# A hybrid encoder layer: GpSimd leaves the keys' stage, weight subtractions move at the cross-attention's end

## The chip, the cores and the metric

One Trainium2 chip, all eight of its cores, one program on each. Every core computes 128 of the 1024 output rows and exchanges nothing with the others. The metric is the device time of one launch in microseconds (us), that of the slowest core; lower is better.

## The reference

One layer over x (1024 x 1024, float32) with memory tokens mem (256 x 1024):

```python
h = x
h = h + parallel_mixer(rmsnorm(h, norm_mix_g), w_in, ...)      # GLA heads and retention heads, then w_out
h = h + cross_attention(rmsnorm(h, norm_x_g), rmsnorm(mem, norm_mem_g), xa_w_q, xa_w_kv, xa_w_o)
h = h + square(relu(rmsnorm(h, norm_ffn_g) @ ffn_w1)) @ ffn_w2
return rmsnorm(h, final_norm_g)
```

In the mixer, the gated linear attention has a log gate for each key and token, `log_sigmoid(g_lr @ w_gate + b_gate) / 16`. Chunks of 64 tokens are summed up into a state that decays by the gates: a key of an earlier token is weighed by exp of the sum of all log gates after it. The retention heads do the same with fixed decays.

## The kernel before, in words

**Tiles and precision.** A core owns tile 0 (its 128 rows) and needs the seven 128-row tiles before it for the state; tile n is the n-th tile back. Matrices are multiplied in three passes of a reduced float32 (F32R): each operand is split into a high half (rounded by ScalarE's copy) and a low half (raw minus high, by VectorE), and the product is high x high + high x low + low x high (`three`, L1432 to L1434). So each weight unit, 128 x 2048 float32 or 1 MB, is loaded by SyncE, rounded by ScalarE (`split_to`, at L641) and subtracted by VectorE (`lo_to`, L1019 for the input projection's units in four parts with a gain, L1022 for the others in one) before TensorE multiplies with it. The units are numbered in the order in which TensorE uses them: 2 to 11 are the input projection, 28 to 31 the cross-attention's output projection (`U_WO`), 32 on the feed-forward (`U_FF`). Raw, high and low halves live in rings of buffers; a load waits until the last use of its buffer is done.

**The keys' stage** (about 14 to 104 us). For each tile n, TensorE computes keys and low-rank gate inputs (`keys`), turns the gate inputs (`turn_glr`), multiplies them with the gate weights (`gates`), and from tile 4 on it computes one half of an own product with a weight unit (`own_products`). ScalarE forms the softplus of the gate in three steps (L690 to L692). VectorE makes the log gate `la` of the tile (`log_gate`, L1050), splits it into `la_hi` (L1059) and `la_lo` (L1060), makes the decayed keys of an earlier tile (`decayed_keys`, L1109 `kdr` to L1115), the tile's low half (L1041) and a weight unit's (L1019). TensorE's `exponents(n)` then multiplies a triangular matrix `later` with the two halves of `la`, and, from tile 2 on, an all-ones matrix `every` with the two halves of the sum of the log gates of tiles 1 to n - 1 (L1486, L1487); ScalarE exponentiates the result (L709). GpSimd keeps that sum (`la_sum_of`: add at L603, high half L607, low half L608), and it subtracts for the low halves of the keys of tiles 2 to 6 (`split_keys_lo`, L511) and for the first of eight column blocks of the raw rows (`split_xf_lo`, L503). From 85 us on the keys' outer products with the raw rows (`turned_keys`) stand between the last own products, then come the own tile's gates (`own_gates`, L1543 on), and `turned_keys` goes on to 136 us.

**What sets the order.** Each engine's queue is written out by hand and is in order: a waiting instruction holds what stands behind it. SyncE's queue holds all loads; `load_xt(n)` waits for the product of tile n - 3.

**The cross-attention's end** (about 225 to 270 us). TensorE's order is written out: products for scores, values and output with turns (transposes by the identity, L1588) between them. VectorE subtracts the low halves of small operands (`low_of`, L1340), takes row maxima (`row_max`, L1346), scales the attention's output by the softmax sums (`weighted`, L1354, L1356), adds to the residual (`add_out`, L1307) and makes the low parts of the turned residual (`h_lo_of`, L1316); between them stand `lo_to` calls. `both_blocks` computes the output projection in units 28 to 31, with `weigh_values(1)` ahead of unit 29, `turn_o(1)` inside it and a turn of the residual inside unit 31. The feed-forward starts with `up(0, 0)`, which wants the residual's low parts.

Of the kernel before, what the change touches and what calls it, by code (L numbers as in the profile page):

```python
# [24 lines left out]
P = 128  # L25
# [39 lines left out]
U_MK = 12  # L65
# [105 lines left out]
def build(nc, xt_in, xr_in, x_in, mem_in, w_in, wk_in, wg_in, consts_in, rope_in, gains_in, gfin_in, out):  # L171
    with ExitStack() as ctx:
# [78 lines left out]
        with ExitStack() as r3:  # L251
# [3 lines left out]
            la_hi = sb("la_hi", [P, GK_COLS], F32R, r3)  # L255
            la_lo = sb("la_lo", [P, GK_COLS], F32R, r3)
# [5 lines left out]
            la_sum = sb("la_sum", [P, GK_COLS], F32, r3)  # L262
            sum_hi = sb("sum_hi", [P, GK_COLS], F32R, r3)
            sum_lo = sb("sum_lo", [P, GK_COLS], F32R, r3)
# [63 lines left out]
        la_taken = sem("la_taken")  # L328
# [161 lines left out]
        def la_parts(n):  # L490

            return (sum_hi[:, :], sum_lo[:, :]) if n == 1 else (la_hi[:, :], la_lo[:, :])
# [31 lines left out]
        def _(sp):  # L524
# [44 lines left out]
            for n in range(XT_SLOTS + 1, TILES):  # L569
                if n == XT_SLOTS + 1:  # L570
                    load_rows(XT_SLOTS)
                    load_unit(U_Q)
                load_xt(n)
                load_rows(n)
                if n == XT_SLOTS + 1:
                    load_unit(U_Q + 1)
                    load_unit(U_Q + 2)
            for u in range(TILES - U_LAG - 1, U_MK + 1):
                load_unit(u)
# [13 lines left out]
        def _(pool):  # L593
# [6 lines left out]
            def la_sum_of(n):  # L600

                pool.wait_ge(la_ready, n + 1)
                G.tensor_tensor(la_sum[:, :], la_sum[:, :], la[:, :], ALU.add).then_inc(la_taken, 1)  # L603
                pool.wait_ge(la_taken, n - 1)

                pool.wait_ge(e_done, n)
                chain.done(G.tensor_copy(sum_hi[:, :], la_sum[:, :]))  # L607
                G.tensor_tensor(sum_lo[:, :], la_sum[:, :], sum_hi[:, :].bitcast(F32), ALU.subtract).then_inc(la_sum_ready, 1)  # L608
                pool.wait_ge(la_sum_ready, n - 1)

            for n in range(2, TILES - 3):
# [1372 lines left out]
```

## Time and profile before

| | us |
|---|---|
| median of 3 runs | 373.21 |
| lowest, highest | 372.19, 373.26 |
| the profiled execution, device time | 373.43 |
| the profiled execution, span of its slowest core (core 4) | 371.6 |
| spans of all cores | 369.0 to 371.6 |

| engine | busy us | share of the span | instructions |
|---|---|---|---|
| TensorE, matmul | 336.9 | 91% | 1864 |
| TensorE, weight load | 285.9 | 77% | 1864 |
| VectorE | 273.7 | 74% | 353 |
| ScalarE | 227.8 | 61% | 336 |
| GpSimd | 32.9 | 9% | 32 |

All rows are of one profiled execution; times count from the start of the core's span. In rows PE is TensorE's matmul, DVE VectorE, ACT ScalarE, POOL GpSimd and SP SyncE; "L1019" is a line of the kernel; `out<-in` names what an instruction writes and reads. A time in brackets is the engine's idle time ahead of an instruction, with what ended it. "xN" merges N consecutive like instructions, and the time is then from the first's start to the last's end. Matmuls overlap, so the pace is read from start to start.

### The profile page before, as it was taken

How to read it: one execution, taken by the hardware profiler on the slowest of the kernel's cores; microseconds unless marked ns; L12 is line 12 of the kernel's file. 1: busy time of each engine (PE TensorE's matmuls, PEld its weight loads, DVE VectorE, ACT ScalarE, POOL GpSimd, SP SyncE). 2: the span in 40 equal slices, each digit the busy share in tenths (PEclk: the TensorE clock that was granted, in tenths of full speed). 3: DMA queues.
4: the chain of work that ended last, by engine and by line, in shares of the span. 5: the costliest groups of instructions: out<-in, count | busy, mean ns of one | idle time of the engine just before them, and what ended most of it. 6: DMA issues, size and time to landing. Idle time of an engine off the chain costs nothing.

```text
span 371.6 us, 4903 instructions; the slowest of 8 cores (369.0 to 371.6 us)
## 1 busy us (share of the span) xinstructions
PE 336.9 (91%) x1864; PEld 285.9 (77%) x1864; DVE 273.7 (74%) x353; ACT 227.8 (61%) x336; POOL 32.9 (9%) x32
## 2 busy tenths in 40 slices
PE   1699789998799999999999999997799989999993
PEld 1699778885588888897998888875587868888772
DVE  2557689999959974666589475668749999999913
ACT  3576776766279824524868295764369578777602
POOL 0000222555100018000000000000000000000000
PEclk9999999999999999999999999998899999999998
DMA  7999963249330020634999969949989999999001
GB/s 165 307 324 334 311 154 108 103 134 328 105 115 1 0 78 36 225 127 160 302 306 312 311 227 295 302 155 302 317 284 227 319 337 327 340 340 314 2 2 56
DMA packets 13382, 78.89 MB, mean 212 GB/s; under 512 B 1616, under 2 KB 1840, under 8 KB 5296
## 3 DMA queue, kind: packets, MB, share of 16 engines
q1 hardware_dynamic: 13216, 78.57, 65.8%
q8 instruction: 15, 0.25, 0.3%
q14 instruction: 7, 0.06, 0.0%
q10 hardware_dynamic: 144, 0.02, 0.0%
HBM read 78.06 MB, written 0.52 MB: 211 GB/s over the span
## 4 chain that ended last, share of the span: by engine, by line
PE 69%; DVE 17%; ACT 6%; issue 3%; DMA 3%; SPq 0%; DVEq 0%; ACTq 0%
PE ps L1432 21%; PE ps L1433 21%; PE ps L1434 21%; DVE w_raw_lo L1022 7%; DVE w_raw_lo L1019 4%; ACT w_hi L641 3%; DMA w_raw<-wk_in 3%; PE ps L1588 3%; DVE kdr L1109 1%; PE ps L1645 1%; ACT gate L744 1%; PE ps L1649 1%; DVE xt_raw_lo L1041 1%; PE ps L1623 1%; DVE yc L1388 1%
## 5 line engine op out<-in xcount | busy, mean ns | idle before, releaser
L1022 DVE TENSOR_TENSOR w_raw_lo<-w_raw,w_hi 128x2048 fp32r<-128x2048 f32 x52 | 117.0, 2284 | 6.9 <-ACT w_hi L641 6.9
L1432 PE MATMUL ps<-w_hi,a_hi 128*128 128x512 f32 (+1 forms) x232 | 93.8, 404 | 17.1 <-DVE w_raw_lo L1123 10.6
L641 ACT ACTIVATE w_hi<-w_raw 128x2048 fp32r<-128x2048 f32 x52 | 97.0, 1906 | 4.1 <-DMA w_raw<-w_in 4.1
L1433 PE MATMUL ps<-w_raw_lo,a_hi 128*128 128x512 f32 (+1 forms) x232 | 91.8, 396 | 0.0
L1432 PEld LDWEIGHTS ps<-w_hi,a_hi 128*128 128x128 f32 x232 | 45.2, 195 | 28.7 <-issue 14.8
L1434 PE MATMUL ps<-w_hi,own_x_lo 128*128 128x512 f32 (+2 forms) x136 | 53.4, 393 | 0.0
L1433 PEld LDWEIGHTS ps<-w_raw_lo,a_hi 128*128 128x128 f32 x232 | 45.4, 196 | 8.2
L1434 PE MATMUL ps<-w_hi,a_lo 128*128 128x512 f32 x96 | 38.3, 399 | 0.0
L1019 DVE SCALAR_TENSOR_TENSOR w_raw_lo<-w_raw,gains,w_hi 128x512 fp32r<-128x512 f32 x40 | 33.6, 899 | 2.7 <-ACT w_hi L641 2.7
L641 ACT ACTIVATE w_hi<-w_raw,gains 128x512 fp32r<-128x512 f32 (+1 forms) x48 | 31.1, 719 | 6.1 <-DMA w_raw<-wk_in 6.1
L1432 PE MATMUL ps<-w_hi,xt_hi 128*128 128x272 f32 x112 | 33.1, 295 | 1.5 <-issue 1.5
L1434 PE MATMUL ps<-w_hi,xt_raw_lo 128*128 128x272 f32 x112 | 32.1, 287 | 0.0
L1433 PE MATMUL ps<-w_raw_lo,xt_hi 128*128 128x272 f32 x112 | 32.1, 287 | 0.0
L1434 PEld LDWEIGHTS ps<-w_hi,own_x_lo 128*128 128x128 f32 x136 | 27.0, 198 | 5.4
L1432 PEld LDWEIGHTS ps<-w_hi,xt_hi 128*128 128x128 f32 x112 | 21.6, 192 | 2.4 <-issue 2.4
L1432 PE MATMUL ps<-k_hi,xf_hi 128*128 128x512 f32 x56 | 22.0, 394 | 0.0
L1433 PE MATMUL ps<-k_lo,xf_hi 128*128 128x512 f32 x56 | 21.9, 390 | 0.0
L1434 PE MATMUL ps<-k_hi,xr_raw_lo 128*128 128x512 f32 x56 | 21.9, 390 | 0.0
L1434 PEld LDWEIGHTS ps<-w_hi,a_lo 128*128 128x128 f32 x96 | 18.5, 192 | 4.3
L1433 PEld LDWEIGHTS ps<-w_raw_lo,xt_hi 128*128 128x128 f32 x112 | 21.4, 191 | 0.0
L1434 PEld LDWEIGHTS ps<-w_hi,xt_raw_lo 128*128 128x128 f32 x112 | 21.4, 191 | 0.0
L1432 PE MATMUL ps<-mem_hi,w_hi 128*128 128x256 f32 x64 | 18.5, 289 | 0.0
(227 smaller groups left out, 576.2 us busy)
## 6 DMA issues: line engine op xcount, KB each, us to landing
w_raw<-w_in SPq DMA_DIRECT2D x62, 1024.0 KB, 10.2
xt_raw<-xt_in SPq DMA_DIRECT2D x7, 512.0 KB, 10.4
xr_raw<-xr_in SPq DMA_DIRECT2D x7, 512.0 KB, 12.4
w_raw<-wk_in SPq DMA_DIRECT2D x3, 528.0 KB, 12.9
mem_raw<-mem_in SPq DMA_DIRECT2D x1, 1024.0 KB, 4.9
w_raw<-wk_in SPq DMA_DIRECT2D x2, 264.0 KB, 5.9
own_x<-xt_in SPq DMA_DIRECT2D x2, 256.0 KB, 4.7
h<-x_in SPq DMA_DIRECT2D x1, 512.0 KB, 13.1
```

The lines of the kernel that those rows point to most:

```text
L641: return A.activation(dst, src, ACT.Copy, scale=scale)
L744: chain.done(A.activation(gate[:, :], xr_raw[:, n - 1, :], ACT.Square, accum_out=stat[:, 16 + n:17 + n]))
L1019: last = V.scalar_tensor_tensor(lo_of(u)[:, c], raw_of(u)[:, c], gains[:, g:g + 1], hi_of(u)[:, c].bitcast(F32), ALU.mult, ALU.subtract)
L1022: last = V.tensor_tensor(lo_of(u), raw_of(u), hi_of(u).bitcast(F32), ALU.subtract)
L1041: V.tensor_tensor(lo, raw, hi.bitcast(F32), ALU.subtract).then_inc(xt_lo_ready, 1)
L1109: V.tensor_scalar(kdr[:, 0:HEADS], consts[:, C_KDEC + n * HEADS:C_KDEC + (n + 1) * HEADS], r, r, ALU.mult, ALU.mult)
L1388: V.tensor_scalar(yc[:, D + (b % 2) * 512:D + (b % 2 + 1) * 512], ps[:, b % 2, :], stat[:, 10:11], 0.0, ALU.mult, ALU.max).then_inc(relu_r ...
L1432: T.matmul(dst, a_hi, b_hi, start=start, stop=False)
L1433: T.matmul(dst, a_hi, b_lo, start=False, stop=False)
L1434: return T.matmul(dst, a_lo, b_hi, start=False, stop=stop)
L1588: last = T.transpose(ps[:, bank, (col + b) * P:(col + b + 1) * P], src[:, b * P:(b + 1) * P], ident)
L1623: last = T.matmul(ps[:, bank, b * 2 * DV:(b + 1) * 2 * DV], src[0:CHUNK, b * P:(b + 1) * P], v_own[0:CHUNK, c:c + 2 * DV], start=True, sto ...
```

## The change

GpSimd's work in the keys' stage goes. The sum of the log gates is kept by VectorE in `log_gate`, in two buffers in turn, and `exponents` multiplies it unsplit, in float32, with the all-ones matrix `ones`. `la_hi` and `la_lo` have two buffers. The low halves of all keys and column block 0 are subtracted by VectorE at new places. SyncE's loads of units 2 to 5 stand elsewhere among the loads of tiles and rows. At the cross-attention's end `lo_to` calls stand earlier or later, unit 30 is subtracted in two halves, and ScalarE rounds one unit after `o_hi_of(1)` instead of before.

```diff
@@ -252,16 +251,14 @@
             tables = sb("tables", [P, NCONST - C_TABLES], F32, r3)
             rope_t = sb("rope_t", [P, TILES, 2, DK // 2], F32, r3)
             la_own = sb("la_own", [P, GK_COLS], F32, r3)
-            la_hi = sb("la_hi", [P, GK_COLS], F32R, r3)
-            la_lo = sb("la_lo", [P, GK_COLS], F32R, r3)
+            la_hi = sb("la_hi", [P, 2, GK_COLS], F32R, r3)
+            la_lo = sb("la_lo", [P, 2, GK_COLS], F32R, r3)
             wg_raw, wg = split_in_place("wg_raw", [P, GK_COLS], r3)
             glr = sb("glr", [P, 2, 3, QUADRANT], F32, r3)
             glr_t = sb("glr_t", [P, 2, P], F32R, r3)
             ln_t = sb("ln_t", [P, 2, GK_COLS], F32, r3)
             la = sb("la", [P, GK_COLS], F32, r3)
-            la_sum = sb("la_sum", [P, GK_COLS], F32, r3)
-            sum_hi = sb("sum_hi", [P, GK_COLS], F32R, r3)
-            sum_lo = sb("sum_lo", [P, GK_COLS], F32R, r3)
+            la_sum = sb("la_sum", [P, 2, GK_COLS], F32, r3)
             ee = sb("ee", [P, 2, GK_COLS], F32, r3)
             k2 = sb("k2", [P, 2, 512], F32, r3)
             rot_a = sb("rot_a", [P, 256], F32, r3)
@@ -489,7 +485,7 @@
 
         def la_parts(n):
 
-            return (sum_hi[:, :], sum_lo[:, :]) if n == 1 else (la_hi[:, :], la_lo[:, :])
+            return la_hi[:, n % 2, :], la_lo[:, n % 2, :]
 
         def split_xf_lo(waiter, engine, f):
@@ -569,13 +565,13 @@
             for n in range(XT_SLOTS + 1, TILES):
                 if n == XT_SLOTS + 1:
                     load_rows(XT_SLOTS)
+                load_xt(n)
+                if n == XT_SLOTS + 1:
                     load_unit(U_Q)
-                load_xt(n)
                 load_rows(n)
-                if n == XT_SLOTS + 1:
-                    load_unit(U_Q + 1)
-                    load_unit(U_Q + 2)
-            for u in range(TILES - U_LAG - 1, U_MK + 1):
+                if XT_SLOTS + 1 < n < TILES:
+                    load_unit(U_Q + n - XT_SLOTS - 1)
+            for u in range(U_Q + PRE - XT_SLOTS, U_MK + 1):
                 load_unit(u)
 
             sp.wait_ge(t_done, KT)
@@ -597,29 +593,6 @@
 
             G.memset(glr[:, :, :, :], 1.0).then_inc(fills, 1)
 
-            def la_sum_of(n):
-
-                pool.wait_ge(la_ready, n + 1)
-                G.tensor_tensor(la_sum[:, :], la_sum[:, :], la[:, :], ALU.add).then_inc(la_taken, 1)
-                pool.wait_ge(la_taken, n - 1)
-
-                pool.wait_ge(e_done, n)
-                chain.done(G.tensor_copy(sum_hi[:, :], la_sum[:, :]))
-                G.tensor_tensor(sum_lo[:, :], la_sum[:, :], sum_hi[:, :].bitcast(F32), ALU.subtract).then_inc(la_sum_ready, 1)
-                pool.wait_ge(la_sum_ready, n - 1)
-
-            for n in range(2, TILES - 3):
-                la_sum_of(n)
-            for n in range(2, TILES - 4):
-                split_keys_lo(pool, G, n)
-
-            la_sum_of(TILES - 3)
-            split_keys_lo(pool, G, TILES - 4)
-            split_xf_lo(pool, G, 0)
-
-            la_sum_of(TILES - 2)
-            split_keys_lo(pool, G, TILES - 3)
-            split_keys_lo(pool, G, TILES - 2)
             pool.wait_ge(t_done, KT)
             G.memset(at[:, :, :], 0.0).then_inc(at_zeroed, 1)
             pool.wait_ge(mem_loaded, 16)
@@ -957,7 +930,7 @@
             o_hi_of(0)
             mv_hi_of(1, 1)
             split_to(U_WO + 4)
-            split_to(U_FF + 2)
+            split_to(U_FF + 1)
             o_hi_of(1)
             split_to(U_FF + 3)
             h_hi_of(1, G_FFN, 0)
@@ -1006,12 +979,26 @@
             V = nc.vector
             chain = Chain(dve, dve_chain)
             low = [U_Q]
+            begun = []
+
+            def lo_first_half():
+
+                u = low[0]
+                begun.append(u)
+                c = slice(0, UNIT // 2)
+                dve.wait_ge(w_hi_ready, u - U_Q + 1)
+                V.tensor_tensor(lo_of(u)[:, c], raw_of(u)[:, c], hi_of(u)[:, c].bitcast(F32), ALU.subtract)
 
             def lo_to(end):
 
                 while low[0] < end:
                     u = low[0]
                     low[0] += 1
+                    if u in begun:
+                        c = slice(UNIT // 2, UNIT)
+                        V.tensor_tensor(lo_of(u)[:, c], raw_of(u)[:, c], hi_of(u)[:, c].bitcast(F32), ALU.subtract)\
+                            .then_inc(w_lo_ready, 1)
+                        continue
                     dve.wait_ge(w_hi_ready, u - U_Q + 1)
                     if u < IN_UNITS:
                         for i in range(HALF_KT):
@@ -1044,10 +1031,8 @@
 
                 dve.wait_ge(ln_ready, n + 1)
 
-                if n > 2:
-                    dve.wait_ge(la_taken, n - 2)
-                dst = (la_own, la_sum)[n] if n < 2 else la
-                V.scalar_tensor_tensor(dst[:, :], ps[:, GATE_BANK, 0:GK_COLS], 0.0, ln_t[:, n % 2, :], ALU.min, ALU.subtract)\
+                dst = (la_own[:, :], la_sum[:, 1, :])[n] if n < 2 else la[:, :]
+                V.scalar_tensor_tensor(dst, ps[:, GATE_BANK, 0:GK_COLS], 0.0, ln_t[:, n % 2, :], ALU.min, ALU.subtract)\
                     .then_inc(la_ready, 1)
                 if n == 0:
                     return
@@ -1056,8 +1041,12 @@
                 if n > 2:
                     dve.wait_ge(e_done, n - 1)
                 hi, lo = la_parts(n)
-                chain.done(V.tensor_copy(hi, dst[:, :]))
-                V.tensor_tensor(lo, dst[:, :], hi.bitcast(F32), ALU.subtract).then_inc(la_lo_ready, 1)
+                chain.done(V.tensor_copy(hi, dst))
+                V.tensor_tensor(lo, dst, hi.bitcast(F32), ALU.subtract).then_inc(la_lo_ready, 1)
+                if 1 < n < TILES - 1:
+                    if n > 2:
+                        dve.wait_ge(la_sum_ready, n - 2)
+                    V.tensor_tensor(la_sum[:, n % 2, :], la_sum[:, (n - 1) % 2, :], dst, ALU.add).then_inc(la_sum_ready, 1)
 
             def gate_weights():
@@ -1128,8 +1117,6 @@
             dve.wait_ge(consts_loaded, 16)
             dve.wait_ge(wg_loaded, 16)
             gate_weights()
-            dve.wait_ge(fills, 1)
-            V.tensor_copy(every[:, :], ones[:, :])
             for n in range(TILES):
                 if n >= 1:
                     glr_t_of(n - 1)
@@ -1138,8 +1125,8 @@
                 if n == 1:
                     dve.wait_ge(tables_loaded, 32)
                     chain.done(V.tensor_copy(later[:, :], mixer_table(C_SUF, P)))
-                if n == 5:
-                    split_keys_lo(dve, V, 1)
+                if n >= 4:
+                    split_keys_lo(dve, V, n - 3)
                 if n == 2 or n >= 4:
                     decayed_keys(n - 2)
                 if n >= 1:
@@ -1149,11 +1136,14 @@
                 if 4 <= n < TILES - 1:
                     xt_lo_of(n + 1)
                 lo_to(n)
+            split_xf_lo(dve, V, 0)
+            split_keys_lo(dve, V, TILES - 3)
             decayed_keys(TILES - 2)
             glr_t_of(TILES - 1)
+            split_keys_lo(dve, V, TILES - 2)
             split_xf_lo(dve, V, 1)
+            log_gate(TILES - 1)
             lo_to(U_VG)
-            log_gate(TILES - 1)
             decayed_keys(TILES - 1)
             split_keys_lo(dve, V, TILES - 1)
             split_xf_lo(dve, V, 2)
@@ -1361,11 +1351,14 @@
             row_max(0)
             lo_to(U_WO + 1)
             low_of(a1_lo, a1_hi, 4, 1, q_hi_ready, q_lo_ready)
+            lo_to(U_WO + 2)
             row_max(1)
             low_of(a0_lo, a0_hi, P_BANK[0], 0, p_hi_ready, p_lo_ready)
+            lo_first_half()
             mv_low(1, 0)
             weighted(0)
             low_of(a0_lo, a0_hi, P_BANK[1], 1, p_hi_ready, p_lo_ready)
+            lo_to(U_WO + 3)
             low_of(a1_lo, a1_hi, OT_BANK[0], 0, o_hi_ready, o_lo_ready)
             mv_low(1, 1)
             lo_to(U_FF)
@@ -1373,9 +1366,10 @@
             low_of(a1_lo, a1_hi, OT_BANK[1], 1, o_hi_ready, o_lo_ready)
             lo_to(U_FF + 1)
             add_out(1, 0, WO_BANK[0])
-            lo_to(U_FF + 3)
+            lo_to(U_FF + 2)
             h_lo_of(1, G_FFN, 0)
             add_out(1, 1, WO_BANK[1])
+            lo_to(U_FF + 3)
             h_lo_of(1, G_FFN, 1)
             lo_to(U_FF + 4)
             dve.wait_ge(rx_ready, 2)
@@ -1483,8 +1477,7 @@
                 if n > 1:
                     if n > 2:
                         pe.wait_ge(la_sum_ready, n - 2)
-                    T.matmul(dst, every[:, :], sum_hi[:, :], start=False, stop=False)
-                    last = T.matmul(dst, every[:, :], sum_lo[:, :], start=False, stop=True)
+                    last = T.matmul(dst, ones[:, :], la_sum[:, (n - 1) % 2, :], start=False, stop=True)
                 last.then_inc(e_done, 1)
 
             def own_products(u):
```

## Rows read from the trace of the kernel before

**Rows 1.** Spans and mean granted clock of the cores, one of eight

```profile
core 7: 370.1 us, clock 0.993
```

**Rows 2.** Busy us of PE, PEld, DVE, ACT, POOL; clock, DMA share, GB/s

```profile
83.00:97.00 14.00, 10.89 (x48) 8.01 (x46) 13.76 (x25) 7.83 (x14) 6.26 (x5) 1.00 0.93 287
...
112.00:140.00 28.00, 28.00 (x133) 23.34 (x132) 24.48 (x43) 18.57 (x27) 0.95 (x1) 1.00 0.10 37
```

**Rows 3.** VectorE's timeline, keys' stage: start, us, instruction

```profile
53.73 3.36 DVE L1019 SCALAR_TENSOR_TENSOR w_raw_lo<-w_raw,gains,w_hi 128x512 fp32r<-128x512 f32 x4
...
74.02 4.39 DVE L1019 SCALAR_TENSOR_TENSOR w_raw_lo<-w_raw,gains,w_hi 128x512 fp32r<-128x512 f32 x4
...
78.97 2.19 DVE L1109 TENSOR_SCALAR kdr<-consts,rstd 128x4 f32<-128x4 f32 x1
...
84.12 0.83 DVE L1060 TENSOR_TENSOR la_lo<-la,la_hi 128x256 fp32r<-128x256 f32 x1
...
88.14 1.25 DVE L1109 TENSOR_SCALAR kdr<-consts,rstd 128x4 f32<-128x4 f32 x1
...
97.76 0.42 DVE L1060 TENSOR_TENSOR la_lo<-la,la_hi 128x256 fp32r<-128x256 f32 x1
98.10 0.28 DVE L1109 TENSOR_SCALAR kdr<-consts,rstd 128x4 f32<-128x4 f32 x1
...
101.24 0.69 DVE L511 TENSOR_TENSOR k_lo<-k,k_hi 128x512 fp32r<-128x512 f32 x1 [0.70 <-ACT k_hi L641]
101.85 1.08 DVE L503 TENSOR_TENSOR xr_raw_lo<-xr_raw,xf_hi 128x896 fp32r<-128x896 f32 x1
```

**Rows 4.** GpSimd's timeline, keys' stage

```profile
79.03 2.11 POOL L503 TENSOR_TENSOR xr_raw_lo<-xr_raw,xf_hi 128x896 fp32r<-128x896 f32 x1 [1.16 <-ACT rstd L666]
```

**Rows 5.** TensorE's timeline, keys' stage

```profile
88.32 0.47 PE L1432 MATMUL ps<-w_hi,a_hi 128*128 128x512 f32 x1 [1.20 <-issue]
...
98.24 0.39 PE L1481 MATMUL ps<-la_hi,later 128*128 128x256 f32 x1 [2.49 <-DVE la_lo L1060]
...
105.77 0.59 PE L1543 MATMUL ps<-la_own,tables 128*128 128x256 f32 x2
```

**Rows 6.** TensorE's timeline, cross-attention's end

```profile
250.45 0.36 PE L1432 MATMUL ps<-mv_hi,a_hi 128*128 128x256 f32 x1 [0.76 <-issue]
...
255.61 0.66 PE L1588 MATMUL ps<-consts,yc 128*128 128x128 f32 x4 [2.17 <-DVE yc L1356]
...
257.97 0.63 PE L1432 MATMUL ps<-w_hi,a_hi 128*128 128x512 f32 x1
...
267.55 0.76 PE L1432 MATMUL ps<-w_hi,a_hi 128*128 128x512 f32 x1 [2.32 <-DVE own_x_lo L1316]
```

**Rows 7.** VectorE's timeline, cross-attention's end

```profile
238.84 0.69 DVE L1346 TENSOR_TENSOR yc<-ps,rm_all 128x512 f32<-128x512 f32 x1 [2.24 <-PE ps L1434]
...
248.06 6.69 DVE L1022 TENSOR_TENSOR w_raw_lo<-w_raw,w_hi 128x2048 fp32r<-128x2048 f32 x3
...
262.66 4.49 DVE L1022 TENSOR_TENSOR w_raw_lo<-w_raw,w_hi 128x2048 fp32r<-128x2048 f32 x2
```

**Rows 8.** ScalarE's timeline, three places

```profile
35.42 2.55 ACT L641 ACTIVATE w_hi<-w_raw,gains 128x512 fp32r<-128x512 f32 x4
...
235.31 1.90 ACT L641 ACTIVATE w_hi<-w_raw 128x2048 fp32r<-128x2048 f32 x1
...
342.80 5.51 ACT L641 ACTIVATE w_hi<-w_raw 128x2048 fp32r<-128x2048 f32 x3
```

**Rows 9.** DMA issues near 15.9, 26.7 and 323.7 us: KB each, us to landing

```profile
w_raw<-w_in SPq DMA_DIRECT2D x1, 1024.0 KB, 17.1
...
xt_raw<-xt_in SPq DMA_DIRECT2D x1, 512.0 KB, 7.8
...
w_raw<-w_in SPq DMA_DIRECT2D x1, 1024.0 KB, 17.0
```

**Rows 10.** Core 0, DMA issue of unit 2 near 15.5 us

```profile
w_raw<-w_in SPq DMA_DIRECT2D x1, 1024.0 KB, 19.3
```

More of the change, by code:

```diff
@@ L207, in build @@
             later = sb("later", [P, P], F32R, sums)
-            every = sb("every", [P, P], F32R, sums)
         rm_all = sb("rm_all", [P, N_MEM])
@@ L327, in build @@
         la_lo_ready = sem("la_lo_ready")
-        la_taken = sem("la_taken")
         la_sum_ready = sem("la_sum_ready")
```

## The prediction

> **What bounds the kernel now.** I read the cores first: the spans lie between 369.0 and 371.6 us, and core 7 has 370.1 us at a clock near 1 [rows 1]. That matters because core 4, the slowest, is slowest through its clock, as comes below. The busy shares say TensorE (91%), but a share is a mean over stages, so I read stretches. From 112 to 140 us TensorE is busy all the time; from 83 to 97 it isn't, while VectorE is busy 13.76 of 14 us and GpSimd 6.26 [rows 2]. So in the last half of the keys' stage VectorE sets the pace. In its timeline the same instruction has two lengths: `la_lo` takes 0.83 us at 84.12 and 0.42 at 97.76; four parts of a weight's low half take 3.36 us at 53.73, 4.39 at 74.02; a 128x4 `kdr` takes 0.28 us at 98.10, 1.25 at 88.14 and 2.19 at 78.97 [rows 3]. The last begins within 0.1 us of a GpSimd subtraction of 2.11 us and ends with it [rows 4]. The long ones all lie beside GpSimd's work, the short ones don't. On TensorE this shows as idle time: 1.20 us before 88.32 and 2.49 us before 98.24 [rows 5]. From there it stays busy to about 250 us.
>
> The second place is the cross-attention's end. TensorE waits 0.76, 2.17 and 2.32 us before 250.45, 255.61 and 267.55, and after the last two a 512-column matmul takes 0.63 us instead of 0.39, with 0.43 from start to start instead of 0.23 [rows 6]: the granted clock is at 1.2 instead of 2.4 GHz. VectorE is why: it subtracts three units in one go from 248.06, 6.69 us, and scales the attention's output only then, and two units from 262.66, 4.49 us, stand ahead of the residual's low parts that end the third wait [rows 6, 7].
>
> **The change, part by part, on core 4.** *Relief.* Without GpSimd, VectorE's stretched instructions return to their short lengths: five `la_lo` give 5 x 0.41 = 2.05 us, two weights' low halves (the one before 74.02 is as long) 2 x 1.03 = 2.06, two `kdr` 0.97 + 1.91 = 2.9: 7.0 us, with 0.7 more in two smaller ones; 7.3 of it lies where VectorE is never idle. *Added to VectorE.* Five gate sums at 0.34 (from the start of `la_lo` at 97.76 to the next start, the same form) are 1.7; five low halves of keys at 0.61 (101.24 to 101.85) are 3.05; one `xr` low part 1.0 [rows 3]: 5.8 us. Removed: two GpSimd instructions a sum and one copy of `every`, at about 24 us, off the path. *TensorE.* Each of six sums is one float32 product instead of two: a 128x256 one is two records with 0.43 us to the next start [rows 5], against 0.24 for the two: +0.19 each, 1.1 in all, mostly in idle time.
>
> VectorE thus gains only 1.5 us, but the order changes too, so I replay the three queues with these steps. `la_lo` of tile 2 ends 0.4 earlier, and TensorE takes 0.2 of that back. VectorE reaches the gate log of tile 6 at 80.2 instead of 83.35. Unit 6 is subtracted by 84.9, and then comes the `xr` part that GpSimd had done by 81.1: ready at 86.0. TensorE is free at 83.2 and waits 2.8 us for it, where it waited 0.65 and 1.20. Unit 6's product begins at 87.5 instead of 88.32. Then VectorE waits 1.6 us for the last gates' turn; the rest is a serial chain: gate log at 93.4, unit 7 subtracted by 97.9, its product from 97.9 instead of 100.20, one wait of 0.3 for the last keys, and the own gates at 103.95 instead of 105.77. **-1.8 us**. After that TensorE is never idle and every load waits for its progress, so the shift carries to 246 us.
>
> *Loads.* SyncE now issues unit 2 behind the fourth tile, which waits for tile 1's product: at about 27.0 us instead of 15.9. Before, it landed 17.1 us after issue, at 33.0, and ScalarE wanted it at 35.42 [rows 8, 9]. The tile behind it landed at 26.69 + 7.8 = 34.5 [rows 9]; the same bytes have then arrived in either order, so unit 2 lands at 34.5 or, shared with the rows behind it, up to 1.9 later: 0 to 1.0 us late on this core, and up to 1.7 on a core that reaches this point with less lead. ScalarE's chain sets the pace there, so the delay passes through. I take **+0.7**. The three later units are wanted 9 us and more apart, and I take no lateness for them.
>
> *Cross-attention's end.* VectorE now subtracts unit 29 before the second row maximum and unit 30 in halves between short steps. Unit 29's high half is there at 237.2, so at 2.2 a unit it occupies 237.3 to 239.5; the row maximum, which waited 2.24 us, moves from 238.84 to 239.5 [rows 7, 8], the weights' low parts to 241.5, and TensorE loses 0.2. From there (old clock): unit 28's product 246.9 to 249.7, no wait for unit 29, the values weighed by 251.2; only unit 31 stands ahead of the scaling, which is done at 252.5. The turn begins at 252.65 instead of 255.61. After waits of 0.25 and 0.1 the output projection ends at 260.8. One unit fewer stands ahead of the residual's low parts, so the first up product begins at 260.9 instead of 267.55 and, after one wait of 0.3 for unit 34, ends at 270.05 instead of 278.0: -7.95. Of that, 2.9 is clock: with the waits gone, the slow matmuls of [rows 6], about fourteen at +0.20, should go too. ScalarE's reordering costs nothing: its splits lead by 2 us.
>
> *Sum.* Core 4: 371.6 - 1.8 - 8.0 + 0.7 = 362.5. But a core whose clock doesn't fall there gains 5.0 only. Core 7 [rows 1]: 370.1 - 1.8 - 5.0 + 0.7 = 364.0, which then is the slowest. The profiled execution took 373.43 us, 1.83 over its span, and 0.22 over the median; so 364.0 + 1.8 = **365.8 us**.
>
> **Rivals.** (a) *The keys' stage gives nothing*: VectorE's 5.8 us of new work eat the relief, as where the stretches were GpSimd's waiting time passed on only in part. For: net 1.5 us is small. Against: the 2.19 us row. 365.8 + 1.8 = 367.6.
> (b) *The clock falls at 83 us.* A wait of 2.3 us was followed by 1.2 GHz before [rows 6], and my 2.8 us one may be: some ten matmuls at +0.20 and a serial chain behind them, 2.0 us: 367.8. Against: 2.49 us at 98.24 was followed by 0.24 a matmul on this core.
> The Trainium skill, "TensorE: Matmul & The Clock Gate", Part 1, has the throttled clock as the default that activity releases, so that a wait costs more than its length; by it (b) comes true, and the rows agree at two waits of three.
> (c) *New waits at the cross-attention's end.* Two units are put ahead of steps that TensorE waits for soon. If none of that finds idle time, unit 29 and both halves of 30, 2 x 2.2 us, fall on the path instead of 0.2: 370.0. Against: the 2.24 us that VectorE was idle there.
> (d) *The feed-forward's loads.* Unit 62 landed 17.0 us after its issue at 323.7, at 340.7; ScalarE took it second of the three from 342.80, at 344.6 [rows 8, 9]: a lead of 3.9. If loads don't come earlier with TensorE, a gain of 5.0 to 8.0 eats it, less 2.4 that VectorE lags behind: up to 2.3 late, 368.1. Against: they are issued as buffers come free.
> (e) *Slower: unit 2 keeps its latency.* The place is ScalarE at 35.4. With the longest latency, 19.3 us [rows 10], it lands at 46.3, 10.9 late, with everything behind it: 365.1 + 9.9 (core 0's lateness; it wants it 1 us later) = 375.0. It decides from 9.2 us late. Against: the 19.3 are a queue that the tile ahead of it shares.
> (f) *Same*: mixtures of (c) and (e), 372.1 to 374.3.
>
> **How the numbers follow.** Forecast 0.60, (a) 0.12, (b) 0.07, (c) 0.09, (d) 0.04, (e) 0.04, (f) 0.04. About 0.3%, 1.1 us, is what a measurement can tell. Faster 0.92, same 0.04, slower 0.04. The range: no lateness of unit 2 (-0.7) and no slow clock anywhere (cores near 1 still lose some at 98 us, -1.0) give 364.0, with 0.4 for my steps 363.6; above, it reaches to (c), 370.0.
>
> **What would show it.** No GpSimd rows between 1 and 130 us; `la_lo` 0.42 and `kdr` 0.28 everywhere; a wait of TensorE near 83 of 2 to 3 us, own gates near 104; waits before 250, 255 and 267 under 0.5 us; clock 1.00 from 250 to 270. A ScalarE wait for `w_raw` near 35 shows the load's price. It is wrong if the own gates come after 106, or if those waits stay.

## The result, and the profile after

The kernel after takes 363.2 us (363.1 to 364.4, 4 runs) against 373.2 (372.2 to 374.9) of the kernel before beside it: ratio 0.9735, 95% interval 0.9693 to 0.9776. The forecast was 365.8 (363.6 to 370.0): the direction was right, the gain was 2.6 us larger, and the time lies 0.4 us under the range. The profiled execution took 363.15 us; its slowest core is now core 5. In some executions of either kernel the cores of one die run at a lower granted clock and the time is 5 to 9% longer; the medians and ratios of this document are of the other executions.

The cores (span, granted clock) of the kernel after, to be held against [rows 1]:

```profile
core 4: 359.0 us, clock 0.995
core 5: 361.1 us, clock 0.988
...
core 7: 359.7 us, clock 0.995
```

Four stretches by the starts of three instructions tell where it went: TensorE's first product with `later` (tile 1, at about 33 us), the first with the own gates (L1543 before, L1536 after; here and in the experiments its weight load is taken, 0.2 us ahead of the matmul that the rows show), and the first ReLU of the feed-forward on VectorE. Microseconds, range over the eight cores:

| | to tile 1 | tile 1 to own gates | own gates to ReLU | ReLU to end |
|---|---|---|---|---|
| before | 32.9 to 35.2 | 70.5 to 72.5 | 169.9 to 172.6 | 93.3 to 93.7 |
| after | 32.6 to 33.5 | 67.4 to 69.7 | 165.0 on all | 93.3 to 93.8 |

Core 4 lost 12.6 us: 2.1 at the start, 2.8 in the keys' stage, 7.55 at the cross-attention's end, 0.15 behind it. Core 7 lost 10.4: 1.7, 4.1, 4.9, and 0.3 back at the end. The first column is scatter in the main, not gain: another profiled execution of the very same kernel after has 32.5 to 35.3 there.

Busy time by stretch, kernel after, core 4, columns as in [rows 2]; GpSimd is gone, TensorE has 13.05 us of 14 instead of 10.89, and VectorE is no longer full:

```profile
83.00:97.00 14.00, 13.05 (x57) 10.18 (x58) 11.54 (x29) 5.69 (x11) 0.00 (x0) 1.00 0.67 213
112.00:140.00 28.00, 28.00 (x149) 23.24 (x148) 19.88 (x34) 15.89 (x27) 5.00 (x3) 1.00 0.11 38
240.00:266.00 26.00, 25.66 (x122) 19.99 (x121) 18.94 (x23) 18.35 (x22) 0.00 (x0) 1.00 0.85 273
```

VectorE's groups of instructions from 36 to 100 us on core 4 (busy us, mean ns), first of the kernel before, then of the kernel after:

```profile
L1019 DVE SCALAR_TENSOR_TENSOR w_raw_lo<-w_raw,gains,w_hi 128x512 fp32r<-128x512 f32 x24 | 22.6, 1000 | 0.0
L1109 DVE TENSOR_SCALAR kdr<-consts,rstd 128x4 f32<-128x4 f32 x6 | 4.9, 819 | 0.2
...
L1060 DVE TENSOR_TENSOR la_lo<-la,la_hi 128x256 fp32r<-128x256 f32 x6 | 4.6, 767 | 0.2
```

```profile
L1006 DVE SCALAR_TENSOR_TENSOR w_raw_lo<-w_raw,gains,w_hi 128x512 fp32r<-128x512 f32 x24 | 16.4, 747 | 0.0
...
L1045 DVE TENSOR_TENSOR la_lo<-la,la_hi 128x256 fp32r<-128x256 f32 x6 | 2.6, 425 | 0.2
L1049 DVE TENSOR_TENSOR la_sum<-la_sum,la 128x256 f32<-128x256 f32 x5 | 2.1, 420 | 0.0
L1098 DVE TENSOR_SCALAR kdr<-consts,rstd 128x4 f32<-128x4 f32 x6 | 1.7, 286 | 0.0
```

The same 24 parts of the weights' low halves cost 6.2 us less, six `kdr` 3.2 less, six `la_lo` 2.0 less: 11.4 us of relief in three groups.

VectorE's timeline on core 4, after: the four parts take 2.7 us in every tile, also where the 3.36 us of [rows 3] stood, and the `xr` low part follows unit 6:

```profile
52.21 2.73 DVE L1006 SCALAR_TENSOR_TENSOR w_raw_lo<-w_raw,gains,w_hi 128x512 fp32r<-128x512 f32 x4
...
79.77 2.74 DVE L1006 SCALAR_TENSOR_TENSOR w_raw_lo<-w_raw,gains,w_hi 128x512 fp32r<-128x512 f32 x4
82.42 1.09 DVE L499 TENSOR_TENSOR xr_raw_lo<-xr_raw,xf_hi 128x896 fp32r<-128x896 f32 x1
```

In the kernel before, this subtraction of GpSimd lay beside the four parts of 3.36 us that began at 53.73 (core 4):

```profile
54.14 1.07 POOL L608 TENSOR_TENSOR sum_lo<-la_sum,sum_hi 128x256 fp32r<-128x256 f32 x1
```

TensorE's timeline on core 4, after: one new wait of 1.3 us at 39, one of 1.70 for that `xr` part, and the own gates at 100.91 instead of 105.77 [rows 5]:

```profile
39.05 0.37 PE L1426 MATMUL ps<-w_hi,xt_hi 128*128 128x272 f32 x1 [1.30 <-issue]
...
83.61 0.47 PE L1426 MATMUL ps<-k_hi,xf_hi 128*128 128x512 f32 x1 [1.70 <-ACT xf_hi L614]
...
100.91 0.59 PE L1536 MATMUL ps<-la_own,tables 128*128 128x256 f32 x2
```

The row names ScalarE's `xf_hi`. The product starts 0.1 us after the `xr` part of 82.42 has ended; the experiment with that part moved shows below which of them it was.

At the cross-attention's end (core 4, after; TensorE, then VectorE) the three waits of [rows 6] are gone. The turn starts at 247.71 with no wait, the feed-forward's first up product at 256.18, the products behind it take 0.39 or 0.40, and unit 30 goes in halves:

```profile
247.71 0.65 PE L1581 MATMUL ps<-consts,yc 128*128 128x128 f32 x4
...
256.18 0.48 PE L1426 MATMUL ps<-w_hi,a_hi 128*128 128x512 f32 x1
```

```profile
232.38 2.29 DVE L1009 TENSOR_TENSOR w_raw_lo<-w_raw,w_hi 128x2048 fp32r<-128x2048 f32 x1 [0.65 <-ACT w_hi L614]
...
236.51 1.22 DVE L990 TENSOR_TENSOR w_raw_lo<-w_raw,w_hi 128x1024 fp32r<-128x1024 f32 x1
...
240.06 1.22 DVE L999 TENSOR_TENSOR w_raw_lo<-w_raw,w_hi 128x1024 fp32r<-128x1024 f32 x1
```

### The profile page after: what moved, and what is told of

It reads as the page before. It is cut to its first block, busy times and chain, and to the rows that moved or that the text cites. A ratio compares the mean times of both kernels' runs of the same rounds, so it can differ in the third digit from the quotient of the medians.

```text
span 361.1 us, 4881 instructions; the slowest of 8 cores (358.5 to 361.1 us)
## 1 busy us (share of the span) xinstructions
PE 336.0 (93%) x1864; PEld 285.1 (79%) x1864; DVE 267.7 (74%) x364; ACT 228.2 (63%) x336; POOL 9.7 (3%) x11
## 4 chain that ended last, share of the span: by engine, by line
PE 83%; DVE 6%; DMA 5%; ACT 3%; issue 2%; SPq 0%; ACTq 0%; DVEq 0%
PE ps L1426 26%; PE ps L1428 25%; PE ps L1427 25%; DVE w_raw_lo L1009 4%; DMA w_raw<-w_in 3%; PE ps L1581 3%; DMA w_raw<-wk_in 2%; ACT w_hi L614 1%; PE ps L1638 1%; PE ps L1480 1%; PE ps L1642 1%; PE ps L1616 1%; DVE yc L1382 1%; PE ps L1629 0%; PE ps L1475 0%
## 5 line engine op out<-in xcount | busy, mean ns | idle before, releaser
L1009 DVE TENSOR_TENSOR w_raw_lo<-w_raw,w_hi 128x2048 fp32r<-128x2048 f32 x51 | 115.0, 2286 | 13.0 <-ACT w_hi L614 13.0
L1426 PE MATMUL ps<-w_hi,a_hi 128*128 128x512 f32 (+1 forms) x232 | 92.6, 399 | 12.9 <-DVE w_raw_lo L1112 9.6
L614 ACT ACTIVATE w_hi<-w_raw 128x2048 fp32r<-128x2048 f32 x52 | 97.3, 1909 | 11.4 <-DMA w_raw<-w_in 11.3
L1427 PE MATMUL ps<-w_raw_lo,a_hi 128*128 128x512 f32 (+1 forms) x232 | 90.3, 389 | 0.0
L1428 PE MATMUL ps<-w_hi,own_x_lo 128*128 128x512 f32 (+2 forms) x136 | 52.6, 387 | 0.0
L1427 PEld LDWEIGHTS ps<-w_raw_lo,a_hi 128*128 128x128 f32 x232 | 44.6, 192 | 8.1
L1426 PE MATMUL ps<-w_hi,xt_hi 128*128 128x272 f32 x112 | 34.0, 304 | 3.1 <-issue 2.5
L1428 PE MATMUL ps<-w_hi,xt_raw_lo 128*128 128x272 f32 x112 | 32.6, 291 | 0.0
L1427 PE MATMUL ps<-w_raw_lo,xt_hi 128*128 128x272 f32 x112 | 32.6, 291 | 0.0
L1006 DVE SCALAR_TENSOR_TENSOR w_raw_lo<-w_raw,gains,w_hi 128x512 fp32r<-128x512 f32 x40 | 27.4, 748 | 2.7 <-ACT w_hi L614 2.7
```

The source lines that it names most:

```text
L614: return A.activation(dst, src, ACT.Copy, scale=scale)
L1006: last = V.scalar_tensor_tensor(lo_of(u)[:, c], raw_of(u)[:, c], gains[:, g:g + 1], hi_of(u)[:, c].bitcast(F32), ALU.mult, ALU.subtract)
L1009: last = V.tensor_tensor(lo_of(u), raw_of(u), hi_of(u).bitcast(F32), ALU.subtract)
L1426: T.matmul(dst, a_hi, b_hi, start=start, stop=False)
L1427: T.matmul(dst, a_hi, b_lo, start=False, stop=False)
L1428: return T.matmul(dst, a_lo, b_hi, start=False, stop=stop)
```

## The experiments

The times of the kernel before beside these runs lie between 372.9 and 373.5 us. What the first run's text calls the feed-forward's first matmul was read at the ReLU behind it, as in the table.

Run 1 is the run of experiment 1, and so on.

**1. The keys' stage alone: GpSimd's removal, with VectorE's new order.** In the kernel after, the unit moves at the cross-attention's end and the load order are as before:

```diff
-            lo_to(U_WO + 2)
             row_max(1)
...
-            lo_first_half()
             mv_low(1, 0)
...
-            lo_to(U_FF + 2)
+            lo_to(U_FF + 3)
             h_lo_of(1, G_FFN, 0)
             add_out(1, 1, WO_BANK[1])
-            lo_to(U_FF + 3)
```

> The kernel after with the cross-attention's end and the loads as before: of the change only GpSimd's removal and VectorE's new order in the keys' stage are left. Theory (relief: GpSimd's instructions stretched those of VectorE beside them): the four parts of a weight unit's low half take 2.73 us in every tile, own gates begin at 100 to 101 us on cores 0, 4 and 7 (before 105.6 to 106.8), the time is about 368.9 us (ratio 0.987 to 0.990), and the stretch from own gates to the FFN's first matmul is as long as before (169.9 to 172.6 us). Rival (the shorter parts come from the loads' new order, as units land at other times): some of the parts stay at 3.36 us, own gates begin after 103.5 us, the time is over 371.

Measured: 369.3 us, ratio 0.9885 (0.9865 to 0.9904). Own gates at 100.7 to 100.8 on cores 0, 4 and 7; tile 1 to own gates 67.2 to 67.3 us on every core, 4.6 less than the mean of before (71.9); the next stretch 171.2 to 171.5. The relief is there without the loads' new order. This run doesn't part the removal from VectorE's new order; run 5 does, as it keeps the order.

**2. The cross-attention's end alone**, the same edit the other way round on the kernel before:

```diff
+            lo_to(U_WO + 2)
             row_max(1)
...
+            lo_first_half()
             mv_low(1, 0)
```

> The kernel before with the weight units' new places at the cross-attention's end; the keys' stage and the loads are as before. Theory (the two parts are independent, and the waits of 2.2 and 2.3 us there and the slow clock between them go): 367.2 us (6 less; ratio 0.980 to 0.986), no wait of TensorE over 0.4 us between 240 us and the FFN's first matmul, own gates still at 105.6 to 106.8. Rival (it is the earlier end of the keys' stage that gives the room for the units): one wait of over 1 us stays, and the time is over 370.

Measured: 367.2 us, ratio 0.9837 (0.9806 to 0.9868), own gates at 104.7 to 106.9, then 165.0 us to the ReLU on all eight cores. The two parts add: 0.9885 x 0.9837 = 0.9724, against 0.9735 for both.

**3. The loads as before**, all else as after:

```diff
-                load_xt(n)
                 if n == XT_SLOTS + 1:
                     load_unit(U_Q)
+                load_xt(n)
                 load_rows(n)
-                if XT_SLOTS + 1 < n < TILES:
-                    load_unit(U_Q + n - XT_SLOTS - 1)
-            for u in range(U_Q + PRE - XT_SLOTS, U_MK + 1):
+                if n == XT_SLOTS + 1:
+                    load_unit(U_Q + 1)
+                    load_unit(U_Q + 2)
+            for u in range(TILES - U_LAG - 1, U_MK + 1):
```

> The kernel after with the loads in the order of before. Theory (the new order costs at the start: TensorE waits 1.3 to 2.2 us ahead of 39 to 40 us where before it waited 0.6): own gates begin 0.7 to 1.7 us earlier than in the kernel after (99.0 to 100.0 on cores 0 and 4), 361.5 to 362.5 us. Rival (the reorder pays, or is neutral, since VectorE and not TensorE sets the stage): 363.2 or more, own gates at 100.6 or later.

Measured: 363.2 us, ratio 0.9720 (0.9704 to 0.9737). By the time, nothing was won, and the theory missed: own gates come at 100.9 on core 0 and 102.4 on core 4. By the stretch, the price shows: tile 1 to own gates takes 67.2 to 67.3 us on all eight cores, where it takes 67.4 to 69.7 after (mean 68.3) and 67.2 to 69.3 (mean 67.8) in the same kernel's second profile, run 11: 0.5 to 1.1 us. The start hid it: this execution reached tile 1 at 33.0 to 35.7. Whether the new order pays some of it back there stays open: in the eight profiles with it the earliest core reaches tile 1 at 32.4 to 32.7 us, in the five with the old order at 32.9 to 33.4. TensorE's wait at 39 to 41 us, core 4:

```profile
40.77 0.37 PE L1427 MATMUL ps<-w_hi,xt_hi 128*128 128x272 f32 x1 [0.57 <-issue]
```

and on core 5 of the kernel after, where ScalarE had waited 1.52 us for the unit, longer, with the low clock behind it (0.43 us for what takes 0.29 on core 4):

```profile
35.49 2.57 ACT L614 ACTIVATE w_hi<-w_raw,gains 128x512 fp32r<-128x512 f32 x4 [1.52 <-DMA w_raw<-w_in]
```

```profile
40.37 0.36 PE L1426 MATMUL ps<-w_hi,xt_hi 128*128 128x272 f32 x1 [2.21 <-issue]
...
44.45 0.79 PE L1426 MATMUL ps<-w_hi,xt_hi 128*128 128x272 f32 x1
45.04 0.43 PE L1427 MATMUL ps<-w_raw_lo,xt_hi 128*128 128x272 f32 x1
```

**4. The `xr` part ahead of unit 6:**

```diff
+                if n == TILES - 1:
+                    split_xf_lo(dve, V, 0)
                 lo_to(n)
-            split_xf_lo(dve, V, 0)
```

> The kernel after with the first part of the rows' low half (xr_lo, 1.08 us) ahead of the low half of weight unit 6 on VectorE. Theory (TensorE's wait of 1.70 us at about 84 to 86 us is for this part, which stands behind unit 6's 2.3 us): the wait falls under 0.3 us, and the waits behind it (0.26 us at 92.7, 1.70 at 90.3 for the last gates' turn) take back at most a half, so 362.0 to 362.6 us. Rival (VectorE is full until the own gates, so the order inside it moves nothing): the last gates' turn and the own gates stand where they stood, within 0.3 us, and the time is 363.2.

Measured: 362.6 us, ratio 0.9705 (0.9686 to 0.9724). The time alone can't be told from that of the kernel after, but tile 1 to own gates takes 65.9 to 67.5 us (mean 66.4, after: 68.3 and 67.8). The wait of 1.70 us is gone, so it was for this part and not for ScalarE's `xf_hi` that the row of after names. What is left on core 4 is 0.33 us, for unit 6's low half, which ends at 83.81 (VectorE, then TensorE):

```profile
80.06 1.09 DVE L499 TENSOR_TENSOR xr_raw_lo<-xr_raw,xf_hi 128x896 fp32r<-128x896 f32 x1
81.07 2.74 DVE L1006 SCALAR_TENSOR_TENSOR w_raw_lo<-w_raw,gains,w_hi 128x512 fp32r<-128x512 f32 x4
```

```profile
83.91 0.47 PE L1427 MATMUL ps<-w_hi,a_hi 128*128 128x512 f32 x1 [0.33 <-issue]
```

**5. GpSimd busy again, on nobody's data.** The tile `pa` is scratch, and nothing waits for it but VectorE's first low part of the values' stage, long after:

```diff
+            for n in range(2, TILES - 1):
+                pool.wait_ge(la_ready, n + 1)
+                for i in range(3):
+                    chain.done(G.tensor_tensor(pa[:, :], pa[:, :], pa[:, :], ALU.subtract))
...
+                if f == 0:
+                    dve.wait_ge(pool_side, 2)
```

> The kernel after, with GpSimd kept busy in the keys' stage on a tile of its own that nobody reads: three tensor_tensor subtractions of 128x256 (float32) after each tile's gate sum, for tiles 2 to 6. Nothing waits for them but the first low part of the values' stage, long after. Theory (GpSimd's instructions stretch VectorE's by being there): parts of the weights' low half beside them go from 2.73 back to 3.0 to 3.4 us, own gates begin 2 to 5 us later than in the kernel after, the time is 365 to 368 us. Rival (what was slow before was the order and the hand-overs, not GpSimd's accesses): within 0.4 us of the kernel after.

Measured: 371.0 us (368.6 to 372.4, 10 runs), ratio 0.9930 (0.9908 to 0.9953); the profiled execution is the fastest of them. Own gates at 104.7 to 107.9; tile 1 to own gates takes 70.9 to 74.4 us (mean 72.8), as long as before or longer. Fifteen instructions that deliver nothing cost 7.8 us by the medians, and 7.4 against run 6, which was measured beside it: more than the 365 to 368 us of the theory. But it isn't the weights' parts that grow (mean 770 ns, 24 of them); it is what stands right behind the gate log (core 4; VectorE, then GpSimd):

```profile
49.57 0.72 DVE L1054 TENSOR_TENSOR la_lo<-la,la_hi 128x256 fp32r<-128x256 f32 x1
50.21 0.83 DVE L1058 TENSOR_TENSOR la_sum<-la_sum,la 128x256 f32<-128x256 f32 x1
50.96 1.63 DVE L1037 TENSOR_TENSOR xt_raw_lo<-xt_raw,xt_hi 128x1024 fp32r<-128x1024 f32 x1
52.52 2.73 DVE L1015 SCALAR_TENSOR_TENSOR w_raw_lo<-w_raw,gains,w_hi 128x512 fp32r<-128x512 f32 x4
```

```profile
49.35 2.16 POOL L602 TENSOR_TENSOR pa<-pa 128x256 f32<-128x256 f32 x3 [6.96 <-DVE la L1044]
```

Three instructions that take 0.43, 0.42 and 1.22 alone take 0.72, 0.83 and 1.63: 1.1 us a tile, 5.5 in five tiles. On core 4 this reaches the time as 4.35 us, 72.4 from tile 1 to own gates against 68.0: TensorE idles 2.65 us more, 1.1 of them in the wait for the `xr` part, which is 2.79 us instead of 1.70, and loses 1.7 us by its clock behind that wait (0.79 from 84 to 92 us):

```profile
86.11 0.47 PE L1437 MATMUL ps<-k_hi,xf_hi 128*128 128x512 f32 x1 [2.79 <-issue]
...
86.69 0.63 PE L1439 MATMUL ps<-k_hi,xr_raw_lo 128*128 128x512 f32 x1
```

This wait is 2.77 to 2.79 us on all eight cores; the clock fell on seven and stayed up on core 6. What the nine slower executions lost beyond the profiled one was not seen.

**6. The same with writes only:**

```diff
-                for i in range(3):
-                    chain.done(G.tensor_tensor(pa[:, :], pa[:, :], pa[:, :], ALU.subtract))
+                for i in range(8):
+                    chain.done(G.memset(pa[:, :], 0.0))
```

> As the run with GpSimd's subtractions, with eight memsets of 128x256 instead in each of the five places, which write and read nothing. Theory (it is GpSimd's reads that VectorE's two-input instructions wait for): the weights' low parts stay at 2.73 to 2.85 us and the time within 0.7 us of the kernel after, 363.2 to 363.9. Rival (any access of GpSimd does it): as with the subtractions, 365 us and over.

Measured: 363.6 us, ratio 0.9736 (0.9713 to 0.9760). GpSimd is busy longer, and nothing on VectorE changes (core 4; VectorE, then GpSimd):

```profile
51.92 0.43 DVE L1054 TENSOR_TENSOR la_lo<-la,la_hi 128x256 fp32r<-128x256 f32 x1
52.26 0.42 DVE L1058 TENSOR_TENSOR la_sum<-la_sum,la 128x256 f32<-128x256 f32 x1
52.60 1.22 DVE L1037 TENSOR_TENSOR xt_raw_lo<-xt_raw,xt_hi 128x1024 fp32r<-128x1024 f32 x1
```

```profile
51.68 3.04 POOL L602 MEMSET pa<- 128x256 f32 x8 [5.79 <-DVE la L1044]
```

The Trainium skill, "SBUF — State Buffer", section "Who interferes with whom", says so: a VectorE instruction with two inputs in SBUF contends with GpSimd where that reads, not where it only writes. Runs 5 and 6 agree, 0.83 against 0.42 us for the same sum.

**7. The keys' low halves of tiles 2 to 6 on GpSimd again:**

```diff
-                if n >= 4:
-                    split_keys_lo(dve, V, n - 3)
+                if n == 4:
+                    split_keys_lo(dve, V, 1)
...
+            for n in range(2, TILES - 1):
+                split_keys_lo(pool, G, n)
...
-            split_keys_lo(dve, V, TILES - 3)
...
-            split_keys_lo(dve, V, TILES - 2)
```

> The kernel after with the keys' low halves of tiles 2 to 6 on GpSimd again (k_lo, 1.70 us each there in the kernel before, 0.69 us each on VectorE), the gate sums still on VectorE and in float32. Theory (relief): VectorE is spared 5 x 0.69 = 3.5 us and pays 0.6 us or more for each of the five beside its own work, so that at least 2.5 us of it come back: 361.5 to 363.5 us, parts of the weights' low half beside a k_lo at 3.0 us or more. Rival (VectorE's busy time simply adds up, and a helper off its path is a gain): the low parts stay at 2.73 us and own gates begin 3 us earlier, 360.0 us.

Measured: 369.0 us, ratio 0.9875 (0.9839 to 0.9911), own gates at 103.7 to 108.8. Both theories fell: VectorE is busy 53.3 us between 36 and 104 (after: 56.7), and yet the stage takes 71.3 to 73.5 us, no less than before. The stretch doesn't fall on the weights' parts (740 ns) but on the gates' chain, for which TensorE waits (core 4; VectorE, GpSimd, TensorE):

```profile
51.38 1.36 DVE L1048 TENSOR_TENSOR la_lo<-la,la_hi 128x256 fp32r<-128x256 f32 x1
...
83.27 1.51 DVE L1052 TENSOR_TENSOR la_sum<-la_sum,la 128x256 f32<-128x256 f32 x1
```

```profile
51.16 1.30 POOL L507 TENSOR_TENSOR k_lo<-k,k_hi 128x512 fp32r<-128x512 f32 x1 [50.02 <-ACT k_hi L617]
...
82.98 1.52 POOL L507 TENSOR_TENSOR k_lo<-k,k_hi 128x512 fp32r<-128x512 f32 x1 [8.26 <-ACT k_hi L617]
```

```profile
88.53 0.58 PE L1427 MATMUL ps<-k_hi,xf_hi 128*128 128x512 f32 x1 [2.19 <-ACT xf_hi L617]
88.91 0.63 PE L1428 MATMUL ps<-k_lo,xf_hi 128*128 128x512 f32 x1
```

Behind TensorE's waits (1.41 and 0.59 us before 52.80 and 54.32, then the 2.19) the granted clock falls on core 4: it is 0.79 from 52 to 60 us and 0.80 from 84 to 92 (stretch; TensorE busy, clock, DMA share, GB/s):

```profile
52.00:60.00 8.00, 6.61 (x38) 0.79 0.65 171
...
84.00:92.00 8.00, 5.81 (x21) 0.80 0.82 217
```

With x the share of a stretch at 1.2 GHz, 1 - x/2 = 0.79 gives 8 x 0.42 = 3.4 us at half speed and 1.7 us lost, 0.80 another 1.6; TensorE idles 1.9 us more than after. The sum, 5.2, is what core 4 takes longer (73.2 against 68.0).

**8 and 9. The two edits at the cross-attention's end, each undone.** In run 8 units 29 and 30 are late again (and ScalarE splits as before); in run 9 unit 34 stands again ahead of the low part:

```diff
-            lo_to(U_WO + 2)
             row_max(1)
...
-            lo_first_half()
             mv_low(1, 0)
...
-            lo_to(U_WO + 3)
             low_of(a1_lo, a1_hi, OT_BANK[0], 0, o_hi_ready, o_lo_ready)
```

```diff
-            lo_to(U_FF + 2)
+            lo_to(U_FF + 3)
             h_lo_of(1, G_FFN, 0)
             add_out(1, 1, WO_BANK[1])
-            lo_to(U_FF + 3)
```

> The kernel after with the first half of the cross-attention's end as before: units 29 and 30 are not subtracted early, ScalarE splits one unit more ahead of the second output half. Theory (each of the two edits there removes its own wait): the waits of 0.8 and 2.2 us ahead of the attention's values and of the turn come back, with some matmuls at the low clock behind the second, the third wait stays away: 3.0 to 4.5 us on top, 366.2 to 367.7 us. Rival (the third wait, with the slow clock behind it, is the bulk, and the early units only fill VectorE's idle time): under 1.5 us on top, 364.7 or less.

> The kernel after with unit 34 again ahead of the residual's second low part; the early units 29 and 30 stay. Theory: one unit's 2.24 us stand ahead of the low part again, so the wait of about 2.2 us before the first up product comes back and the matmuls behind it may run at the low clock: 2.2 to 4.2 us on top, 365.4 to 367.4 us; the waits at 247 to 256 us stay away. Rival (with unit 29 and 30 out of the way early, VectorE has room for unit 34 there): under 1.0 us on top, 364.2 or less.

Measured: 367.4 us, ratio 0.9843 (0.9825 to 0.9861), and 367.0 us, ratio 0.9832 (0.9804 to 0.9860). Own gates to ReLU takes 168.0 to 169.3 us without the first edit and 166.9 to 168.4 without the second: 3.0 to 4.3 and 1.9 to 3.4 over 165.0 (the least of each on the cores whose clock stayed up), together 4.9 to 7.7, which is what the two gave (4.9 to 7.6). Each brings back its own waits and not the other's (TensorE, core 4; run 8, then run 9):

```profile
246.42 0.35 PE L1423 MATMUL ps<-mv_hi,a_hi 128*128 128x256 f32 x1 [0.76 <-issue]
...
251.58 0.66 PE L1578 MATMUL ps<-consts,yc 128*128 128x128 f32 x4 [2.12 <-DVE yc L1346]
```

```profile
260.17 0.47 PE L1425 MATMUL ps<-w_hi,a_hi 128*128 128x512 f32 x1 [2.31 <-DVE own_x_lo L1306]
...
261.33 0.63 PE L1426 MATMUL ps<-w_raw_lo,a_hi 128*128 128x512 f32 x1
```

**10 and 11. Both improvements together, and the kernel after once more.** Run 10 has the edits of runs 3 and 4; run 11 has none.

> The kernel after with the rows' first low part ahead of weight unit 6 and the loads in the order of before: both edits of VectorE's relief, without the reorder. Theory (the two add up; the reorder costs nothing once VectorE sets the pace): 362.0 to 362.9 us, as with the first edit alone, no wait of TensorE over 0.7 us at 36 to 41 us nor at 80 to 88 us. Rival (each takes away one of two waits in series): 361.4 us or less.

> The kernel after itself, beside the last version on the same chip. Theory: 363.1 to 363.6 us, 0.4 to 1.2 over the version with the two edits. Rival (the difference is a chip's or a day's scatter): within 0.3 of it.

Measured, on one chip: 361.4 us, ratio 0.9688 (0.9665 to 0.9711), against 364.0 us, ratio 0.9761 (0.9736 to 0.9786). The rival came out in run 10, if only just at its bound of 361.4: the two waits stand in series, and taking both away gives more than either alone. Run 11 missed both of its expectations: the kernel after is 0.4 us above its range, and the two versions are 2.6 us apart instead of 0.4 to 1.2. Tile 1 to own gates takes 65.8 to 65.9 us on all eight cores (run 11: 67.2 to 69.3; run 3: 67.2 to 67.3), on the mean 2.0 us of the 2.6. So this version beats the kernel after by 0.75%.

## Why the forecast was right, and where it wasn't

- *The place and the cause*: right. GpSimd stretches VectorE's instructions. Run 1 shows the keys' stage gaining without the other two edits, and run 5, in the new order, brings the stage back to 72.8 us with useless reads (before 71.9, after 68.3, means of the cores), while run 6 with writes doesn't.
- *Relief, 7.0 us*: mis-sized, and this is the step that failed. I took 3.36 us [rows 3] as the free length of the weights' four parts and counted only two units over it. It was stretched too; the free length is 2.73. The parts gave 6.2 us instead of 2.06. `kdr` (3.2 against 2.9) and `la_lo` (2.0 against 2.05) were right. The prediction's sentence that the long ones lie beside GpSimd's work and the short ones don't was wrong for this row: GpSimd's `sum_lo` of 54.14 lies beside it. With the 5.8 us of new work as forecast, VectorE gains 11.4 - 5.8 = 5.6 us instead of 1.5, and TensorE turns 3.6 of it into time on core 4.
- *Keys' stage, -1.8*: without the loads it is -3.6 on core 4 (70.8 to 67.3). On core 7 it is -5.2 (72.4 to 67.2), as its clock had fallen behind the 2.46 us wait at 97.9 (1.00 from 97 to 104 us after). That is the second term that failed: I had it as -1.0 in the range only, though core 7 carried the forecast and six of the eight cores of before (all but 0 and 4) had this slow stretch. Core 7, before (TensorE, its weight loads, VectorE, ScalarE and GpSimd busy; clock, DMA share, GB/s):

```profile
97.00:104.00 7.00, 6.11 (x22) 4.93 (x23) 4.75 (x13) 1.01 (x2) 0.00 (x0) 0.76 0.03 13
```

- *Loads, +0.7*: right in sign and size, on the stretch (mean +1.1, core 5 +2.5; 67.2 to 69.7; mean +0.5 in the second profile). Its mechanism (ScalarE waits for unit 2) shows on core 5. The median of the times doesn't show it. Rival (e) needed 9.2 us of lateness; ScalarE waited 0.6 on core 4 and 1.5 on core 5.
- *TensorE's 2.8 us wait near 83*: right in place and cause, 1.70 in size. VectorE's wait for the last gates' turn, forecast 1.6, took 1.70.
- *Cross-attention's end, -7.95 and -5.0*: -7.55 on core 4 and -4.9 on core 7. Right in place, cause and size. With the 4.86 us by which core 4's own gates are earlier added back, the turn stands at 252.6 where 252.65 was forecast, and the first up product at 261.0 where it was 260.9. The small waits of 0.25, 0.1 and 0.3 us didn't come: no core of after waits over 0.15 us there. The clock's share is right too: the three waits took 5.2 us of TensorE on each core of before; the four cores whose clock stayed up there gained 4.9, the two with one slow stretch (1 and 5) 6.5, the two with two (3 and 4) 7.5. Runs 8 and 9 show which edit takes which wait away.
- *Rivals*: (a) and (c) did not come. (b) did not come, as the wait was 1.70 us; but run 7 has a wait of 2.19 us and run 5 one of 2.8 us, the length forecast, at the same place, and 0.63 us a matmul behind it on eight and on seven of eight cores. At the forecast wait, (b) was far likelier than its 0.07: that it stayed away is owed to the shorter wait, and so to the relief that was sized too small. The Trainium skill's rule named there ("TensorE: Matmul & The Clock Gate", Part 1), by which a wait costs more than its length, fits run 7 and seven cores of run 5, and not core 4 of after. (d) cost nothing: the last stretch is unchanged.

Sum for the median: forecast -1.1 for keys and loads, measured -3.5 on the mean of the cores (71.9 to 68.3), 2.4 more. That this is nearly the 2.6 us is partly chance. Core 7, forecast as the slowest with 364.0, has 359.7: 3.0 us more gained in keys and loads, 1.7 in the start's scatter, less 0.4 behind. But core 5 is now the slowest, at 361.1, through its late unit 2 and the low clock behind it. The range's lower end took off the lateness and the slow clock but kept the relief at its size, so the time fell under it. What sets the start's scatter of 3 us between cores and executions was not tried and stays open.

## What to carry to other kernels

Before an instruction's duration is taken as its free length, lay it beside the other engine's rows and take the shortest seen in the same form on any core. A helper that reads SBUF beside VectorE's two-input instructions is paid for in VectorE's time, and what counts is which instruction it meets: 1 us on a chain that TensorE waits for cost more than the 3.5 us of work it took away. A gain on one stretch can hide in the scatter of an earlier one, so compare stretches between two landmarks core by core, and not only times.

## What the runs showed of the hardware

- A VectorE instruction with two inputs in SBUF that starts while GpSimd runs a two-input instruction there ends a fixed time behind it, longer the more columns it has, so it seems to stand still until then: in run 7 `la_lo` ends at 52.74, 0.28 us after GpSimd's 52.46, and `la_sum` at 84.78, 0.28 after 84.50; in run 5 `la_lo` ends at 50.29, 0.28 us after the first of GpSimd's three (49.35 + 0.66). Over all cores of the kernel before and of runs 5 and 7, 104 `la_lo` and 48 `la_sum` (256 columns) end 0.28 to 0.29 us after, 73 weight parts (512) 0.55 to 0.56, and 24 `xt_raw_lo` (1024) 1.08, with no exception.
- One tensor input is enough where it lies in SBUF: `kdr` of [rows 3] waited for GpSimd's end [rows 4], and so did the cast `la_hi` three times (0.82 to 0.85 us for 0.29). Instructions with an input from the matmul's result bank `ps` weren't held: `la` took 0.42 us and `k<-ps,kdr,ee` 0.48 beside GpSimd as alone.
- A start shortly ahead of GpSimd's doesn't tell who waits: in run 7 `la_lo` began at 82.93, 0.05 us ahead, and took 0.42; `kdr` of [rows 3] began 0.06 us ahead of GpSimd's 79.03 and was held for 2.19.
- Eight memsets in a row (3.04 us) beside the same instructions cost VectorE nothing.
- The clock fell on TensorE behind waits of 2.8 (run 5, seven of eight cores), 2.46 (core 7, before), 2.21 (core 5, after) and 2.2 us (run 7, all cores), but also behind 2.0 (run 11, core 0), 1.85 (run 4, core 0) and 1.41 and 0.59 with 0.9 us of products between (run 7, core 4). It stayed up behind 2.8 (run 5, core 6), 2.49 (core 4, before) and 1.70. In run 8 the same wait of 2.12 us was followed by 0.63 us a matmul on core 0 and by 0.39 on core 4: its length alone doesn't tell.
